# Another order of products, convolution taps and turns in the attention of a two-block kernel's second block

**Profile.** How to read it: one execution, slowest core, us unless ns; L and a number is a source line. 1 busy time by engine, 2 the same in 40 slices (tenths; PEclk the granted TensorE clock), 3 DMA queues, 4 the chain that set the end, 5 groups by cost and what they waited for, 6 DMA issues and landing times. The chain is left out here.

```text
span 1665.1 us, 31606 instructions
## 1 busy us (share of the span) xinstructions
PE 1561.2 (94%) x12800; PEld 1483.2 (89%) x12800; DVE 1142.2 (69%) x2162; ACT 821.1 (49%) x1495; POOL 57.0 (3%) x60
## 2 busy tenths in 40 slices
PE   5989998999988899989999989999999798999997
PEld 3878998999987888989999988899999788998997
DVE  2567457788535684477887677977877669777874
ACT  2543544565433445446565564464455554644453
POOL 0000001000000000010000110000000100000000
PEclk9899999999998999999999999999999899999999
DMA  9644555465564445454655543353345432543430
GB/s 360 235 153 152 203 194 186 152 228 202 191 266 156 174 177 203 166 195 157 222 202 206 189 159 127 113 193 127 130 175 177 152 127 102 191 141 129 174 128 26
DMA packets 42048, 288.89 MB, mean 173 GB/s; under 512 B 4624, under 2 KB 6672, under 8 KB 7472
## 3 DMA queue, kind: packets, MB, share of 16 engines
q1 hardware_dynamic: 38880, 280.83, 45.6%
q10 hardware_dynamic: 3024, 6.03, 1.0%
HBM read 284.75 MB, written 2.10 MB: 172 GB/s over the span
## 5 line engine op out<-in xcount | busy, mean ns | idle before, releaser
L1852 DVE TENSOR_TENSOR w_lo<-ring,w_hi 128x1024 fp32r<-128x1024 f32 x436 | 526.7, 1229 | 311.5 <-ACT w_hi L1526 309.5
L1236 PE MATMUL bank<-h_hi,w_hi 128*128 128x256 f32 x2256 | 636.9, 290 | 11.7 <-ACT h_hi L1585 7.4
L1237 PE MATMUL bank<-h_hi,w_lo 128*128 128x256 f32 x2256 | 626.7, 285 | 0.0
L1242 PE MATMUL bank<-h_lo,w_hi 128*128 128x256 f32 x2256 | 579.1, 285 | 0.0
L1526 ACT ACTIVATE w_hi<-ring 128x1024 fp32r<-128x1024 f32 x436 | 447.5, 1053 | 93.9 <-PE bank L1242 93.7
L1236 PEld LDWEIGHTS bank<-h_hi,w_hi 128*128 128x128 f32 x2256 | 438.1, 194 | 23.7 <-issue 19.9
L1237 PEld LDWEIGHTS bank<-h_hi,w_lo 128*128 128x128 f32 x2256 | 438.2, 194 | 0.5 <-issue 0.5
L1242 PEld LDWEIGHTS bank<-h_lo,w_hi 128*128 128x128 f32 x2256 | 409.2, 194 | 0.3 <-DVE h_lo L1857 0.2
L1236 PE MATMUL bank<-a_hi,w_hi 128*128 128x256 f32 x352 | 99.6, 283 | 0.0
L1237 PE MATMUL bank<-a_hi,w_lo 128*128 128x256 f32 x352 | 98.3, 279 | 0.0
L1242 PE MATMUL bank<-a_lo,w_hi 128*128 128x256 f32 x352 | 98.1, 279 | 0.0
(11 more groups left out here) (331 smaller groups left out, 2392.4 us busy)
## 6 DMA issues: line engine op xcount, KB each, us to landing
ring<-weights SPq DMA_DIRECT2D x266, 1024.0 KB, 4.8
pos_bias<-scratch ACTq DMA_DIRECT2D x4, 512.0 KB, 7.1
x<-x_t ACTq DMA_DIRECT2D x1, 1024.0 KB, 6.5
scratch<-line ACTq DMA_DIRECT2D x1, 1024.0 KB, 8.2
mem_x<-mem_t ACTq DMA_DIRECT2D x1, 1024.0 KB, 6.8
out_t<-x SPq DMA_DIRECT2D x2, 512.0 KB, 2.6
co<-const SPq DMA_DIRECT2D x1, 462.0 KB, 6.8
levels_f<-levels ACTq DMA_DIRECT2D x1, 448.0 KB, 13.0
```

Source lines behind the costliest of these rows:

```text
L1236: pe.matmul(to, WH[:, b % SPLIT, o, :], hi[:, k, :], start=(i == 0), stop=False)
L1237: pe.matmul(to, WL[:, b % SPLIT, o, :], hi[:, k, :], start=False, stop=False)
L1242: last = pe.matmul(to, WH[:, b % SPLIT, o, :], lo[:, k, :], start=False, stop=(i == n - 1))
L1852: ve.tensor_tensor(WL[:, b % SPLIT], ring_half(b), WH[:, b % SPLIT].bitcast(F32), ALU.subtract).then_inc(w_lo_v, 1)
```

**Old kernel.**

| what | value |
|---|---|
| median of 3 runs | 1667.3 us (1666.31 to 1677.12) |
| the profiled execution's own time | 1666.87 us |
| span of its profile | 1665.1 us |
| busy: PE, DVE, ACT | 1561.2 us (94%), 1142.2 us (69%), 821.1 us (49%) |
| mean granted TensorE clock | 0.969 |

**Computes.**

```python
for l in range(DEPTH):                                   # DEPTH = 2
    h = rmsnorm(x, norm_pre[l])
    (hq, hf_f, hf_b, hi, hz, ca, cb, cz, sb, sc, sv, sz,
     aq, ak, av, az, mq, mz) = split_cols(h @ w_in[l])   # 256 columns each; ak, av 128
    y_hg = hgrn2_branch(hq, hf_f, hf_b, hi, hz, ...)     # gates from sigmoid(hf_f), sigmoid(hf_b), two scans
    y_cf = conformer_branch(ca, cb, cz, ...)             # 31 taps over ca * sigmoid(cb), layer norm
    y_sc = short_conv_branch(sb, sc, sv, sz, sc_w[l])    # sb * (3 taps over sc * sv) * silu(sz)
    y_at = window_attention(aq, ak, av, ...) * silu(az)  # 4 heads of 64, with a sink
    mem_kv = rmsnorm(mem, mem_norm[l]) @ w_mem_kv[l]
    y_mem = memory_cross_attention(mq, mem_kv) * silu(mz)
    merged = sum(sigmoid(h @ w_gate[l, n]) * (yb @ w_branch[l, n]) for n, yb in branches)
    x = x + rmsnorm(merged @ w_out[l], norm_post[l])
```

**Change tried.** The weights of block 2 are read in another order, and the products are made in that order: the first product of `ca` joins the two of `mq` in one group; `sc` is split over the place before the turn of a0 and the filling of a1; the forward forget gates (`hff`) are made in a1's output and before its turn; the backward ones (`hfb`), which stood behind the attention with `hq` and `hi`, are made one before each turn of w0 and w1. Taps: two groups now stand after the logits of a1 and none after `av`; those after the logits of w0 and w1 stand after the turns of a0 and a1. `sconv` and the products `mz` and `sz` with their gating (`z`) come one place later. The results `y_mem` and `y_at` lie where `sig2` is, and the exponentials of the forget gates (`hg_exp`) begin just behind `pos_bias`.

```diff
-        ak_tiles = [tile_cols("w_in_2", l, [(OFF2["ak"] + DH * j, DH)] * 2) for j in range(2)]
-        by_name = [("mq", in_tiles("mq")), ("ca", in_tiles("ca")), ("cb", in_tiles("cb")), ("aq", in_tiles("aq")),
-                   ("ak", ak_tiles), ("av", in_tiles("av", 1))]
-        by_name += [(c, in_tiles(c)) for c in ("sb", "sc", "sv", "mz", "sz", "hff", "az")]
+        by_name = [(c, in_tiles(c)) for c in ("mq", "ca", "cb", "aq")]
+        by_name += [("ak", [tile_cols("w_in_2", l, [(OFF2["ak"] + DH * j, DH)] * 2) for j in range(2)]),
+                    ("av", in_tiles("av", 1))]
+        by_name += [(c, in_tiles(c)) for c in ("sb", "sc", "hff", "sv")]
+        by_name += [("hfb0", in_tiles("hfb")[:1]), ("mz", in_tiles("mz")), ("hfb1", in_tiles("hfb")[1:])]
+        by_name += [(c, in_tiles(c)) for c in ("sz", "az")]
...
+        def made_by(kind, c, j, **more):
+            return fm(kind, t[c][j], j=j, l=l, **more)
+
+        def p2(c, j):
+            return made_by("p2", c, j, what=c, src="h")
...
-        mq = [st.ps for st in p.together([fm("p2", t["mq"][j], what="mq", j=j, l=l, src="h") for j in range(2)])]
+        firsts = p.together([p2("mq", 0), p2("mq", 1), p2("ca", 0)])
+        mq, cau = [st.ps for st in firsts[:2]], [firsts[2].ps]
         a0 = att("mem", l, 0, 4, S, 0, mq + kv_taken[l], kv_taken[l])
-        cau = [fm("p2", t["ca"][j], what="ca", j=j, l=l, src="h").ps for j in range(2)]
+        cau.append(p2("ca", 1).ps)
         for j in range(2):
-            fm("cb", t["cb"][j], j=j, l=l, a=cau[j])
-        aq = [fm("p2", t["aq"][j], what="aq", j=j, l=l, src="h").ps for j in range(2)]
+            made_by("cb", "cb", j, a=cau[j])
+        aq = [p2("aq", j).ps for j in range(2)]
         a1 = att("mem", l, 1, 4, S, 1, mq, [])
+        conv(2)
+        ak = [p2("ak", j).ps for j in range(2)]
+        av = token_tiles(t["av"], 1, what="av", l=l, src="h")
+        sbu, scu, svu, hf = [], [], [], []
+        att_out(a0, [filled(lambda j=j: sbu.append(p2("sb", j))) for j in range(2)])
+        w0 = att("win", l, 0, 4, S, 0, aq + ak, av)
+        scu.append(p2("sc", 0))
+        o0 = att_turn(a0, 0)
         conv()
-        ak = [fm("p2", t["ak"][j], what="ak", j=j, l=l, src="h").ps for j in range(2)]
-        av = token_tiles(t["av"], 1, what="av", l=l, src="h")
+        att_out(a1, [filled(lambda: scu.append(p2("sc", 1))),
+                     filled(lambda: hf.append(made_by("hf", "hff", 0, dir=0).ps))])
+        w1 = att("win", l, 1, 4, S, 1, aq, av)
+        hf.append(made_by("hf", "hff", 1, dir=0).ps)
+        o1 = att_turn(a1, 0)
         conv()
-        scs = []
-        fills = [filled(lambda c=c, j=j: scs.append(fm("p2", t[c][j], what=c, j=j, l=l, src="h")))
-                 for c in ("sb", "sc") for j in range(2)]
-        att_out(a0, fills[:2])
-        w0 = att("win", l, 0, 4, S, 0, aq + ak, av)
-        conv()
-        o0 = att_turn(a0, 0)
-        att_out(a1, fills[2:])
-        w1 = att("win", l, 1, 4, S, 1, aq, av)
-        conv()
-        o1 = att_turn(a1, 0)
-        scu, sbu = scs[2:], scs[:2]
-        svu = []
-        att_out(w0, [filled(lambda j=j: svu.append(fm("sv", t["sv"][j], j=j, l=l, after=[scu[j].ps]).ps))
-                     for j in range(2)])
-        p.add("sconv", l=l, after=svu + [u.ps for u in sbu])
-        z("mem", l, t["mz"], [(o0, o1)] * 2, 0.5)
+        att_out(w0, [filled(lambda j=j: svu.append(made_by("sv", "sv", j, after=[scu[j].ps]).ps)) for j in range(2)])
+        hf.append(fm("hf", t["hfb0"][0], dir=1, j=0, l=l).ps)
         q0 = att_turn(w0, 0)
         conv()
-        att_out(w1, [lambda: z("sc", l, t["sz"], [()] * 2, 0.5)])
-        hf = [fm("hf", t["hff"][j], dir=0, j=j, l=l).ps for j in range(2)]
+        p.add("sconv", l=l, after=svu + [u.ps for u in sbu])
+        att_out(w1, [lambda: z("mem", l, t["mz"], [(o0, o1)] * 2, 0.5)])
+        hf.append(fm("hf", t["hfb1"][0], dir=1, j=1, l=l).ps)
         q1 = att_turn(w1, 0)
+        z("sc", l, t["sz"], [()] * 2, 0.5)
         z("at", l, t["az"], [(q0, q1)] * 2, 0.5)
         zend(l)
-        hg = [tile_cols("w_in_2", l, [(OFF2[c] + P * j, P)]) for c in ("hfb", "hq", "hi") for j in range(2)]
+        hg = [tile_cols("w_in_2", l, [(OFF2[c] + P * j, P)]) for c in ("hq", "hi") for j in range(2)]
         u = p.matrix(hg)
-        hf += [fm("hf", u[j], dir=1, j=j, l=l).ps for j in range(2)]
         p.add("hgf", l=l, after=hf)
...
-        ypre = {"mem": place("y_mem", [P, 2, S], 56320), "at": place("y_at", [P, 2, S], 58368)}
+        ypre = {"mem": place("y_mem", [P, 2, S], 20480), "at": place("y_at", [P, 2, S], 22528)}
...
-        EX = place("hg_exp", [P, 2, 2, S], 55328)
+        EX = place("hg_exp", [P, 2, 2, S], 56320)
```

More of the change, by code:

```diff
@@ L529, in conv @@
         def conv(n=1):
-            for _ in range(min(n, len(taps))):
+            for _ in range(n):
                 k0, k1 = taps.pop(0)
                 p.add("cconv", l=l, k0=k0, k1=k1)
+        def made_by(kind, c, j, **more):
+            return fm(kind, t[c][j], j=j, l=l, **more)
+        def p2(c, j):
+            return made_by("p2", c, j, what=c, src="h")
         def filled(f):
@@ L577, in plan2 @@
         p.add("hgf", l=l, after=hf)
         p.add("cfin", l=l)
-        hq = [fm("p2", u[2 + j], what="hq", j=j, l=l, src="h").ps for j in range(2)]
+        hq = [fm("p2", u[j], what="hq", j=j, l=l, src="h").ps for j in range(2)]
         p.add("hgscan", l=l)
-        hv = token_tiles(u[4:6], 2, what="hv", l=l, src="h")
+        hv = token_tiles(u[2:4], 2, what="hv", l=l, src="h")
         sc_taken = []
```

**Effect.** Change in run time: +0.78%.

The changed kernel is slower: 1685.11 us median (1679.55 to 1692.55, 8 runs) beside 1668.63 us for the kernel before (1666.31 to 1677.12, 8 runs). The ratio is 1.0078, with a 95% interval of 1.005 to 1.0106. The profiled execution took 1679.55 us, its span is 1677.8 us and its mean granted clock 0.962. The changed file is 6 lines longer, so L1403 of before is L1409 of after, L1410 is L1416, L1852 is L1858, L2127 is L2133 and L2260 is L2266.

What follows compares the result with a forecast made beforehand. In block 2 TensorE was taken to set the end, held up by VectorE. Terms 6.4 + 3.2 + 2.5 - 2 gave about 10 us gained: 1657 us, range 1650 to 1667.

Steps and rivals of the forecast that it cites:

- the term for the waits for probs_t: Block 2, before the value products: of 6.5 us TensorE waits for probs_t in both layers, half should go, 3.2 us.
- The waits for o_tm: Block 2, before the turns: TensorE's waits for o_tm should vanish, 6.4 us in both layers.
- New waits: Where a turn's product comes before taps that then delay the next copy, new waits may return 2 us.
- One and a half of the two dips of the clock: Block 2, dips at mean clock 0.83 cost about 1.7 us each; one and a half counted as gone, 2.5 us.
- A third product in the first group and the new addresses: A third product joined to the first two changes little; new addresses cost nothing by themselves.
- The backward forget products: Two products moved between logits and turns add cover; results come before the forget chain needs them; no separate size given.
- The way to slower that it named: VectorE stays limiter, removed waits reappear at next probs_t or logits; 3 us more per layer, about 1673 us; slower 0.04.
- That all waits and dips named came to 16.3 us: All named waits and dips total 16.3 us, so a gain over 1% (16.7 us) is unlikely, chance 0.1.

**Why the prediction was wrong.**

The prediction was 1657 us, about 10 us faster, within 1650 to 1667. The kernel became slower by 0.78% (1685.11 beside 1668.63 us).

The step that failed is the term for the waits for probs_t, the transposed probabilities that VectorE copies out of PSUM for the value products. Half of these waits was to go; they grew from 6.5 to 17.0 us, and the clock lost more with them.

The main cause: at two places in each layer, the turns of the two halves of the memory attention, the change set a product, and with it the splitting of a weight block, ahead of a group of convolution taps that had filled VectorE's time during the exponentials. VectorE then idled 3.26 us for the block's high part, which ScalarE makes only after four exponentials, and did 1.2 us of splitting and 2.46 us of taps just when TensorE wanted the copy of the transposed probabilities. TensorE waited 3.92 us at each of the four places, and ran at half clock after it. With the taps put back ahead of the product at these four places, and all else of the change kept, the ratio to the kernel before was 0.9978 instead of 1.0078.

The sums of the profiles, all in us. "From the bias" is the span from the first issue of the position bias to the end. The steps ahead of it are the same in all, yet their length varied by up to 12.7 us from one profile to another, so they are left out. The waits are those of TensorE for probs_t and for o_tm, the normalized result of the attention that a turn reads, from 980 to 1120 and 1300 to 1480 us. "Clock" is the time lost to it, (1 - granted clock) times 5 us, over windows of 5 us from 1000 to 1100 and 1345 to 1455 us.

| kernel | from the bias | waits for probs_t | waits for o_tm | clock | the three |
|---|---|---|---|---|---|
| before | 699.1 | 6.5 | 6.4 | 3.4 | 16.3 |
| changed | 710.6 | 17.0 | 0 | 11.9 | 28.9 |
| taps back ahead of the product | 694.0 | 6.4 | 1.4 | 1.7 | 9.5 |
| weight block held until after the copy | 690.1 | 1.0 | 3.6 | 3.4 | 8.0 |
| new order at two turns, rest as before | 723.3 | 19.8 | 4.6 | 15.4 | 39.8 |
| waits filled with 96 more matmuls | 703.9 | 4.6 | 1.4 | 1.1 | 7.1 |

The three named losses grew by 28.9 - 16.3 = 12.6 us, and the part from the bias by 11.5 us, so they carry the outcome. Some of the half clock falls into a wait and is counted twice: in the changed kernel it began about 0.9 us before the end of one of the long waits, which makes about 0.5 of the 11.9 us. The sums follow the other kernels as well: 6.8 us less for a part 5.1 us shorter, 8.3 less for 9.0 shorter, 23.5 more for 24.2 longer. In the last kernel the doubled products add about 4 x 2.8 = 11.2 us, 18.3 us in all, 2.0 more than before for a part 4.8 us longer. With the block held, the 3.4 us of the clock are lost from 1005 to 1015 and from 1345 to 1355 us, ahead of the turns. The changed kernel's median lies 5.6 us above its profiled execution, so its profile shows rather too little of the loss.

Point by point:

- The waits for o_tm, 6.4 us, were to vanish. Right: none is left in the changed kernel's list, as a product of about 2.8 us covers the normalization.
- Half of the waits for probs_t, 3.2 us, was to go. Wrong, and the failing step: they grew by 10.5 us, from 6.5 to 17.0 us. The prediction counted how much VectorE had to do (2.46 us per group of taps, all of which remain) and not what it was doing while it waited for other engines.
- New waits, where a product comes before taps that delay the next copy, were to return 2 us. The mechanism was named, but as a small term. It came to four waits of 3.92 us. What was left out is that a product also releases the splitting of a block six ahead, that this splitting stands in VectorE's order at the next step of the list, and that its high part stands behind the exponentials in ScalarE's. The Trainium skill says of ScalarE and VectorE, in Perfetto Trace Analysis, section "Tensor Engine Instruction (MATMUL, LD_WEIGHTS)", that they are strictly first in, first out. The trace agrees: the taps, which needed nothing, started only after the 3.26 us that the instruction ahead of them waited; put back ahead of it, they started without idle time.
- One and a half of the two dips of the clock, 2.5 us, was to go. Wrong: the loss to the clock rose from 3.4 to 11.9 us. With the waits filled by 96 further matmuls the dips went and the kernel took a ratio of 0.9993 instead of 1.0078, so the waits made them. The Trainium skill tells of such a cycle in TensorE: Matmul & The Clock Gate, section "HAM oscillation — how this bites in real kernels": a wait, there for a DMA, throttles the clock and the next work starts at half speed. The trace agrees, with means of 0.66, 0.66, 0.70 and 0.83 in the four 10 us windows around the waits.
- A third product in the first group and the new addresses were to cost next to nothing. Not refuted: with the taps put back they are all in place, and the kernel is not slower than before (ratio 0.9978, 0.995 to 1.0007).
- The backward forget products were to add cover. This stays open: with them, the first group and the first taps back in their old places, the ratio was 1.0131, but its interval (1.0073 to 1.0188) overlaps that of the changed kernel, and the products were not moved by themselves.
- The way to slower that it named (each removed wait comes back at the next probs_t, with longer stretches at half clock, 1673 us) comes nearest to what happened, but it took VectorE's load for the reason. With the same load and only the order changed, the loss was gone (0.9978). It was sized at 3 us a layer; the three losses of the table grew by 12.6 us in the two layers together.
- That all waits and dips named came to 16.3 us bounds what the change can win. It bounds no loss, and here the waits for probs_t and the loss to the clock grew.

The forecast size was not out of reach: with the weight block held until after the copy, and everything else of the change in place, the ratio is 0.9921, the waits for probs_t are 1.0 us and those for o_tm 3.6 us in both layers.

**What to carry to other kernels.**

When engines walk through one list, ask of each piece of work that moves what the engine was waiting for at its old place: work that needs nothing belongs into another engine's long operation (here four exponentials), ahead of any instruction that has to wait. A product brings more than matmuls: whatever its end releases (here the splitting of a weight block on two engines) lands in those engines' order too, so write out the new order of the engine that feeds the waiting one. And count a long wait of TensorE more than once: here 4.1 us more of named waits came with 8.5 us more lost to the clock.

**What was not expected of the hardware.**

Adding work made the kernel faster: with 96 more matmuls of the kind that takes about 0.12 us each, inside the waits, the ratio to the kernel before fell from 1.0078 to 0.9993. The work fitted into the waits (17.0 us of them became 6.0 us, for 11.2 us of matmuls), and what it gained was the clock: the loss to half clock in these stretches fell from 11.9 to 1.1 us. Each wait of 3.92 us in the changed kernel was followed by work at half clock. A shorter wait was followed by half clock in some cases and not in others. In the kernel before, waits of 1.88 us (layer 0) and 1.66 us (layer 1) came just ahead of its two dips; in the kernel with the taps put back, whose waits here are 1.8 us and less, there was one dip in the two layers together.
